# A hybrid mixer block with a mixture of experts: order of the last units' products, and three buffers for their rows

### What is the reference?

```python
def _expert_ffn(t, idx, wts, w1, w3, w2):
    n, d = t.shape
    flat_e = idx.reshape(-1)
    ...
    buf = jnp.zeros((n_blocks * EXPERT_BLOCK, d), t.dtype).at[dest].set(t[tok])
    ...
    def expert_block(args):
        xb, e = args
        return (jax.nn.silu(xb @ w1[e]) * (xb @ w3[e])) @ w2[e]

    yb = lax.map(expert_block, (buf.reshape(n_blocks, EXPERT_BLOCK, d), block_expert))
    y_rows = yb.reshape(-1, d)[dest] * wts.reshape(-1)[order][:, None].astype(t.dtype)
    return jnp.zeros_like(t).at[tok].add(y_rows)
...
            x = x + mod[5][:, None] * f.reshape(b, s, d)
    return _rmsnorm(x, final_norm_w)
```

### What was edited?

TensorE runs the next light unit's up products ahead of a unit's down products behind the last double unit too (VectorE and GpSimd follow with the same order). Light units get three buffers for rows, three places for their indices and three semaphores for landed stores, one for each slot. At the start GpSimd stores dummy rows once for each of now four semaphores. At the end the sync engine waits for the landed stores of each slot in a loop of ROUNDS passes.

```diff
+    ysb += [at(f"ysb{1 + j}", SLOTS * 3 * UNIT * 4 + 2048 * j - 2048, [P, S]) for j in range(1, SLOTS)]
...
+    rows_landed = [y_out[0], rows_out1, rows_out2]
+    idx_used = c_in
+    row_place = (0, 2, 3)
...  (sync engine, behind the loop that loads weights)
         nh = sp.value_load(nbk[0:1, 0:1], min_val=0, max_val=MAXU)
-        for h, last in enumerate((n, nh)):
-            sp.wait_ge(y_out[h], last * 16 + 16)
-            sp.sem_inc(rows_home, 1)
+        sp.wait_ge(y_out[1], nh * 16 + 16)
+        sp.sem_inc(idx_used, 1)
+        with sp.Fori(0, ROUNDS) as i:
+            with sp.If(i * SLOTS < n):
+                for j in range(SLOTS):
+                    with sp.If(i * SLOTS + j < n):
+                        sp.wait_ge(rows_landed[j], i * 16 + 32)
+                        sp.sem_inc(idx_used, 1)
         for c in range(NCH):
             sp.dma_start(gat[:, :, c, :], ybuf.rearrange("(k c p) n -> p k c n", k=2, p=P)[:, :, c, :]
...  (TensorE, unit)
                 if ahead:
                     down(0, j, u + 1, here)
-                else:
-                    with pe.If(nh <= k):
-                        down(0, j, u + 1, here)
                 with pe.If(n > u + 1):
 
                     up_and_gate(0, (j + 1) % SLOTS, u + 2, then, True)
...
+                if heavy:
+                    with pe.If(nh > k):
+                        down(1, j, k + 1, here)
                 if not ahead:
-                    with pe.If(nh > k):
-                        if heavy:
-                            down(1, j, k + 1, here)
-                        down(0, j, u + 1, here)
+                    down(0, j, u + 1, here)
...  (VectorE)
+        def rows_out(h, count, full_at, j=0, turn=0):
 
             v.wait_ge(y_full[h], full_at)
-            v.wait_ge(y_out[h], 16 * count)
-            TT(ysb[h][:, :], YB[h], G2[:, :], ALU.mult).then_inc(y_read[h], 1)
+            v.wait_ge(*((y_out[1], 16 * count) if h else (rows_landed[j], turn * 16 + 16)))
+            TT(ysb[h or row_place[j]][:, :], YB[h], G2[:, :], ALU.mult).then_inc(y_read[h], 1)
...
-                                with v.If(k >= nh):
-                                    rows_out(0, u + 1, u + 1)
                                 with v.If(u + 1 < n):
                                     silu_times(0, u + 2)
                                     token_columns(0, u + 1)
-                                with v.If(k < nh):
-                                    if heavy:
+                                if heavy:
+                                    with v.If(k < nh):
                                         rows_out(1, k + 1, k + 1)
-                                    rows_out(0, u + 1, u + 1)
+                                rows_out(0, u + 1, u + 1, (q + 1) % SLOTS, i * SLOTS + (q + 1) // SLOTS)
...  (GpSimd)
-                                with g_.If(k >= nh):
-                                    rows_home_at(0, bass.ds(u * 2, 1), u + 2)
                                 with g_.If(u + 1 < n):
                                     g_.wait_ge(xt_full[0], u + 1)
                                     gather(0, bass.ds(u * 2 + 6, 1), u + 2)
-                                with g_.If(k < nh):
-                                    if heavy:
+                                if heavy:
+                                    with g_.If(k < nh):
                                         rows_home_at(1, bass.ds(u * 2 + 1, 1), k + 2)
-                                    rows_home_at(0, bass.ds(u * 2, 1), u + 2)
+                                rows_home_at(0, bass.ds(u * 2, 1), u + 2, (q + 1) % SLOTS, i * SLOTS + (q + 1) // SLOTS)
```

More of the change, by code:

```diff
@@ L455, in build @@
     tabt = at("tabt", 193728 + C_PERM * 4 + up(NTAB * 4), [P, NTAB], U32)
-    idx = at("idx", m0, [P, 4], U32); m0 += 32
+    idx = at("idx", m0, [P, 2 * SLOTS], U32); m0 += 32
     xr = [at(f"xr{h}", m0 + 2048 * h, [P, S]) for h in range(2)]; m0 += 4096
@@ L516, in build @@
         [sem(f"{name}{h}") for h in range(2)] for name in "at_full at_ready y_full y_read y_out xr_in".split()]
-    w13_free, idx_used, ohs_ready, rows_home = map(sem, "w13_free idx_used ohs_ready rows_home".split())
+    w13_free, ohs_ready, rows_out1, rows_out2 = map(sem, "w13_free ohs_ready rows_out1 rows_out2".split())
     idx_ready = [sem(f"idx_ready{q}") for q in range(4)]
+    rows_landed = [y_out[0], rows_out1, rows_out2]
+    idx_used = c_in
+    row_place = (0, 2, 3)
     w_in = [[sem(f"w_in{j}_{k}") for k in range(3)] for j in range(SLOTS)]
@@ L1664, in silu_times @@
             TT(sg[h][:, :], sg[h][:, :], HB[h][:, S // 2:S], ALU.mult).then_inc(act_ready[h], 1)
-        def rows_out(h, count, full_at):
+        def rows_out(h, count, full_at, j=0, turn=0):
             v.wait_ge(y_full[h], full_at)
-            v.wait_ge(y_out[h], 16 * count)
-            TT(ysb[h][:, :], YB[h], G2[:, :], ALU.mult).then_inc(y_read[h], 1)
+            v.wait_ge(*((y_out[1], 16 * count) if h else (rows_landed[j], turn * 16 + 16)))
+            TT(ysb[h or row_place[j]][:, :], YB[h], G2[:, :], ALU.mult).then_inc(y_read[h], 1)
         def hb(ap, n):
@@ L2289, in gather, with scatter, rows_home_at @@
             gather_at(h, idx[:, h:h + 1])
-        def scatter(h, rows_):
+        def scatter(place, rows_, landed):
             g_.sem_inc(idx_used, 1)
             G_.indirect_dma_start(out=row_half, in_=rows_[:, :], in_offset=None,
[L2295 to L2301, removed]
+                                  out_offset=bass.IndirectOffsetOnAxis(ap=idx[:, 2 + place:3 + place], axis=0),
+                                  bounds_check=4 * S - 1, oob_is_err=False).then_inc(landed, 16)
+        def rows_home_at(h, col, count, j=0, turn=0):
+            place, landed = (1, y_out[1]) if h else (row_place[j], rows_landed[j])
+            g_.wait_ge(landed, 16 * count - 16 if h else turn * 16 + 16)
+            G_.tensor_copy(idx[:, 2 + place:3 + place], tabd[:, col]).then_inc(idx_ready[2 + h], 1)
             g_.wait_ge(idx_ready[2 + h], count)
             g_.wait_ge(y_read[h], count)
[L2304 to L2312, removed]
+            scatter(place, ysb[place], landed)
+        first_out = [rows_landed[0], y_out[1], *rows_landed[1:]]
+        for place, landed in enumerate(first_out):
+            G_.tensor_copy(idx[:, 2 + place:3 + place], QC[:, Q_DUMP:Q_DUMP + 1]).then_inc(*((idx_ready[2 + place], 1) if place < 2 else t(pool_c)))
+            if place < 2:
+                g_.wait_ge(idx_ready[2 + place], 1)
+            t.settle()
+            scatter(place, CT[:, C_GE:C_GE + S], landed)
+        for landed in first_out:
+            g_.wait_ge(landed, 16)
         g_.wait_ge(slot_ready, 1)
```

### What did one profiled run look like?

How to read it: one execution, slowest core, us unless ns; L and a number is a source line. 1 busy time by engine, 2 the same in 40 slices (tenths; PEclk the granted TensorE clock), 3 DMA queues, 4 the chain that set the end, 5 groups by cost and what they waited for, 6 DMA issues and landing times.

```text
span 1124.7 us, 16336 instructions
## 1 busy us (share of the span) xinstructions
PE 1072.2 (95%) x5795; PEld 684.5 (61%) x5795; DVE 563.6 (50%) x1007; ACT 321.2 (29%) x563; POOL 175.3 (16%) x255
## 2 busy tenths in 40 slices
PE   6999999999999999999999998999999999978986
PEld 4788888888777777877888775333333333322333
DVE  4777777667776778776644547121111121111214
ACT  4543222226544654533533342000000000000003
POOL 0000020001110324452000100222121121211220
PEclk9999999999999999999999999999999999999999
DMA  9522756540111222332222889999999999999975
GB/s 383 209 94 83 282 175 242 207 169 20 57 57 57 77 75 95 113 113 88 100 94 77 335 338 349 417 422 423 425 425 423 424 424 426 427 426 423 424 312 232
DMA packets 41995, 279.52 MB, mean 249 GB/s; under 512 B 7802, under 2 KB 8186, under 8 KB 30144
## 3 DMA queue, kind: packets, MB, share of 16 engines
q1 hardware_dynamic: 34496, 264.68, 58.6%
q0 software_dynamic: 7424, 13.80, 3.5%
HBM read 273.84 MB, written 13.40 MB: 255 GB/s over the span
## 4 chain that ended last, share of the span: by engine, by line
PE 77%; DMA 14%; DVE 5%; ACT 2%; issue 2%; SPq 0%; POOL 0%; DVEq 0%; POOLq 0%; ACTq 0%
PE psum L719 73%; DMA ering<-in_wb 6%; DMA ering<-in_wa 4%; PE psum L1069 2%; PE psum L735 1%; DMA gat<-expert_rows 1%; DMA xr<-token_rows,tabt 1%; DMA Hx<-in_xT 1%; PE psum L759 1%; DMA xr<-token_rows,idx 1%; DVE ring_lo L1601 0%; DVE amx L1888 0%; DVE sc L1877 0%; DVE orow L2202 0%; ACT hcx L1287 0%
## 5 line engine op out<-in xcount | busy, mean ns | idle before, releaser
L719 PE MATMUL psum<-ering,xs 128*64 128x512 f32 x1056 | 238.4, 603 | 17.4 <-DMA ering<-in_wa 7.8
L719 PE MATMUL psum<-Hhi,ring_hi 128*128 128x512 f32 x472 | 188.1, 399 | 0.2
L719 PE MATMUL psum<-Hlo,ring_hi 128*128 128x512 f32 x472 | 185.4, 393 | 0.2 <-DVE Hlo L1601 0.2
L719 PE MATMUL psum<-Hhi,ring_lo 128*128 128x512 f32 x472 | 183.4, 391 | 0.0
L719 PEld LDWEIGHTS psum<-ering,xs 128*64 128x64 f32 x1056 | 74.8, 138 | 160.0 <-issue 144.0
L1601 DVE TENSOR_TENSOR ring_lo<-ring,ring_hi 128x1024 fp32r<-128x1024 f32 x87 | 107.0, 1230 | 100.0 <-ACT ring_hi L1287 98.6
L1601 DVE TENSOR_TENSOR sg<-sg,psum 128x256 f32<-128x256 f32 x66 | 27.8, 421 | 238.8 <-ACT sg L1287 237.7
L719 PE MATMUL psum<-ering,at 128*64 128x512 f32 x528 | 119.5, 598 | 2.6 <-ACT at L1287 2.5
L1287 ACT ACTIVATE ring_hi<-ring 128x1024 fp32r<-128x1024 f32 x87 | 92.2, 1060 | 68.3 <-DMA ring<-in_stream 43.1
L719 PEld LDWEIGHTS psum<-Hhi,ring_hi 128*128 128x128 f32 x472 | 88.9, 188 | 20.2 <-issue 1.0
L719 PEld LDWEIGHTS psum<-Hhi,ring_lo 128*128 128x128 f32 x472 | 88.6, 188 | 19.7
(11 more groups left out here) (358 smaller groups left out, 1417.5 us busy)
## 6 DMA issues: line engine op xcount, KB each, us to landing
ering<-in_w SPq DMA_DIRECT2D x28, 2048.0 KB, 20.6
ering<-in_wb SPq DMA_DIRECT2D x28, 2048.0 KB, 26.7
ering<-in_wa SPq DMA_DIRECT2D x28, 2048.0 KB, 22.0
ring<-in_stream SPq DMA_DIRECT2D x87, 512.0 KB, 4.1
ada_ring<-in_stream SPq DMA_DIRECT2D x32, 512.0 KB, 3.6
ada<-in_adaw SPq DMA_DIRECT2D x4, 2048.0 KB, 10.3
Am<-decay_rows POOLq DMA_DIRECT2D x8, 512.0 KB, 4.3
gat<-expert_rows SPq DMA_DIRECT2D x4, 1024.0 KB, 7.9
```

The lines of the kernel that those rows point to most:

```text
L719: return nc.tensor.matmul(out, lhsT, rhs, start=start, stop=stop)
```

### How fast was the old version?

| | before |
|---|---|
| median of 3 runs | 1125.4 us (1124.54 to 1126.83) |
| profiled execution, its own time | 1126.53 us |
| its span | 1124.7 us |
| PE busy | 1072.2 us (95%) |
| DVE busy | 563.6 us (50%) |
| POOL busy | 175.3 us (16%) |
| chain that ended last: PE / DMA / DVE | 77% / 14% / 5% |
| weight loads (w, wa, wb) | 28 each of 2048 KB |

### Faster or slower?

Run time went up by 0.82%.

The change made the kernel slower: 1136.8 us (median of 5 runs, 1133.51 to 1137.72) against 1126.8 us for the kernel before in the same runs, ratio 1.0082 (95% interval 1.0067 to 1.0096). The profiled execution took 1136.83 us with a span of 1135.0 us, 10.3 us over the span before.

A forecast was written before the change was run, and what follows sets the result against it. TensorE was taken to set the pace in the last three units and the sync engine to decide the end. The sum -2.65 + 7.7 = +5.0 us gave a forecast of 1130.4 us, range 1126.5 to 1136.0.

The forecast's parts named there:

- The price of the loop: Sync engine's end loop: 14 empty passes between last store's landing and gathered-row load, 0.55 us each, 7.7 us added.
- The strongest counter-case: Sync engine's end loop: an empty pass is nearly free (0.1 us), time falls to about 1124.2 us; chance of faster 0.07.
- The order of the products: TensorE, units 25 to 27: the new order covers waits for its own unit's activation with other products, saving 2.65 us.
- the claim on the weights: TensorE, last three units: the weights have landed, so it waits only for its own unit's activation; no separate size given.
- The three buffers: VectorE, row stores: the third buffer removes waits that lie beside TensorE's products, not on the path; no size given.

### Why the direction was right and the size wrong

**Main cause.** The kernel lost 9 to 10 us (1136.8 against 1126.8 us, ratio 1.0082), most of it because the sync engine walks 14 empty passes of a loop between the landing of the last store and the load of the gathered rows: 7.84 us from the landing to that load, against 0.24 us before. Put into the kernel before by itself, this loop gave ratio 1.0075 and the same 7.84 us. With the loop cut from 24 to 10 passes, so that no empty pass is left, and nothing else altered, the changed kernel fell from 1136.8 to 1129.1 us, ratio 1.0014, and the load went out 0.77 us behind the landing.

**The price of the loop: right.** The prediction took 0.55 us a pass and 7.7 us in all, from the 16.8 us in which the sync engine had run through 15 empty passes of the weight loop unseen. Measured: 7.6 us more, 0.505 us for an empty pass with one test. The 0.55 was chosen between a third and all of the 1.1 us that a pass with three tests took, which left 5 to 15 us open; that it came so close is in part luck. The strongest counter-case, that an empty pass is nearly free, fell. Most of a pass is time between instructions: the records of a pass are some 38, 45, 32 and 53 ns (registers, two branches, an addition), 0.17 of 0.505 us; the rest stands as "issue" in the chain. The Trainium skill, page "Perfetto Trace Analysis", section "Sequencer-only Instruction (DRAIN, etc)", says that the profiler records the execution alone and neither fetch and decode nor the wait for a semaphore; this trace agrees, with 0.34 of 0.505 us unrecorded; what fills these 0.34 us the trace doesn't show.

**The order of the products: the term that failed.** The prediction counted on the new order saving 2.65 us of TensorE's short waits for VectorE and ScalarE in the last three units, since "the weights have landed". The stretch of these units, from the transpose of unit 25's activation to the end of the last down products, became 1.47 us longer instead (30.29 to 31.76 us). The step that failed is the claim on the weights: it held for the old order alone. In the kernel before, unit 27's first matrix (in_wa) was issued at 1059.01 and landed 23.6 us later. The issue, from the timeline of the sync engine:

```profile
1059.01 0.34 SPq L662 DMA_DIRECT2D ering<-in_wa  x1
```

and the time to landing, from the DMA issues of 1055 to 1075 us (KB, us):

```profile
ering<-in_wa SPq DMA_DIRECT2D x1, 2048.0 KB, 23.6
```

That is at 1082.6; its up products began at 1085.90, so the slack was 3.3 us. The new order moves these products forward by more than the waits, since unit 26's down products (3.65 us) go behind them too: counted from the transpose of unit 25, TensorE came to them after 17.30 us before and after 12.00 us in the changed kernel, 5.3 us earlier. There it was ready at 1081.46, and the matrix, issued at 1059.70 and 23.8 us on its way, landed at 1083.5:

```profile
1059.70 0.34 SPq L666 DMA_DIRECT2D ering<-in_wa  x1
```

Up to that landing it stood idle, and the down products it could have done meanwhile had been put behind. That the weights were late is shown by the pair with lighter loads: where the third matrices of units 25 to 27 were loaded to a sixteenth, the first matrix of unit 27 landed 15.7 us after issue, and the new order shortened the stretch by 2.50 us (30.29 to 27.79 us), close to the 2.65 us of the forecast. These 27.79 us, the wait of 2.20 us and the 1.69 us by which unit 27's up products took longer (8.78 against 7.09) make 31.68 us, nearly all of the 31.76. The mechanism holds; it needs weights that are there.

**The clock is a side effect.** Behind the wait of 2.20 us the granted clock of TensorE (the share of full speed that its throttle lets through) fell to half, 1.2 GHz. Windows of the changed kernel (stretch, length, busy time of PE, PEld, DVE, ACT, POOL, granted clock, DMA share, GB/s):

```profile
1081.40:1083.60 2.20, 0.06 (x1) 0.00 (x0) 0.54 (x1) 0.38 (x1) 0.81 (x1) 1.00 1.00 425
1084.50:1087.00 2.50, 2.50 (x8) 0.90 (x6) 0.00 (x0) 0.00 (x0) 0.00 (x0) 0.50 1.03 433
1088.50:1092.40 3.90, 3.90 (x21) 1.38 (x17) 0.00 (x0) 0.00 (x0) 0.00 (x0) 1.00 0.49 204
```

In the changed kernel with its loop cut to 10 passes the clock stayed at 1.00 behind a like wait (1.98 us):

```profile
1085.00:1087.00 2.00, 1.74 (x8) 0.74 (x10) 0.00 (x0) 0.00 (x0) 0.64 (x1) 1.00 1.02 418
```

There TensorE then waited 1.37 us for the second matrix, and the stretch was 31.43 us, nearly the 31.76 us with the lower clock. In the changed kernel the second matrix landed at 1060.13 + 28.4 = 1088.5 us, and the slow half of the products was just done by then: the next load of TensorE's stationary operand (PEld) waited for it.

```profile
1088.56 0.42 PEld L728 LDWEIGHTS psum<-ering,xs 128*64 128x64 f32 x4 [0.44 <-DMA ering<-in_wb]
```

So the landing of the second matrix sets this time and the clock hides in it. That TensorE's clock follows how busy it has lately been is stated by the Trainium skill, page "TensorE: Matmul & The Clock Gate", Part 1; the trace agrees where the clock fell behind the idle 2.2 us, and the other kernel shows that a like wait need not bring it.

**The three buffers.** They were forecast to lie beside the path. With 10 passes and the old order put back, the stretch was 30.32 us against 30.29 before, so they neither gave nor cost time there. That kernel's time, though, was 1131.0 us against 1127.6 before, ratio 1.0034, and 1.9 us above the one with the new order, though its trace shows the shorter stretch. Of this loss the trace shows 0.5 us more from the last landing to the load and 0.6 us more in the last store; the rest is not settled. With the lighter loads the time did follow the stretch: the new order with three buffers took 1124.5 us, the old order with one 1127.2. So what the order costs with full loads is shown by the traces and not by the times, and that the buffers cost something outside the stretch is not excluded.

**The sum.** The forecast was 1130.4 us (1126.5 to 1136.0), 5.0 us above the 1125.4 us of the kernel before: -2.65 for the order and 7.7 for the loop. The traces show 10.3 us: 7.6 of the loop, 1.47 of the order (4.1 us on the other side of its term), 0.86 ahead of the place where the order changes and 0.4 behind the issue of the load of gathered rows. The first of the two terms, that of the order, had the wrong sign. With 1.47 in its place the forecast would have been 1134.6 us, still within the range. That 1136.8 us passed its upper end by 0.8 us took other things too: the kernel before itself took 1126.8 us in the runs of the comparison, 1.4 us more than the forecast started from.

### What carries over to other kernels?

Where an engine waits for the last of something and then releases the end of a kernel, count what it executes between that landing and the release: passes of a fixed-length loop that do nothing lie there in full (0.505 us each here), though the table of busy times doesn't count them. Before work that needs data is moved ahead of work that doesn't, subtract its new start from the landing of that data, by issue time and time to landing; the move shifts it by the whole block it overtakes (3.65 us here) on top of the waits it is to cover.

### What did the hardware show unexpectedly?

- One empty pass of a loop with one test took 0.505 us on the sync engine, of which only 0.17 us is recorded as instructions.
- A wait of TensorE of 2.20 us was followed by some 3 us at a granted clock of 0.50 in one kernel, a wait of 1.98 us by none in another.
- A 2 MB load issued behind others, at a DMA share of 1.0 and 425 GB/s, landed 23.8 us after its issue; with about 4 MB less ahead of it, after 15.7 us.
